# Joining the step sequences of eight experts in a two-layer hybrid backbone kernel

### Which function is being tuned?

```python
def swiglu(h, wg, wu, wd):
    return (jax.nn.silu(h @ wg) * (h @ wu)) @ wd

def moe_swiglu(h, w_router, wg, wu, wd):
    ...
    combine = jnp.sum(jax.nn.one_hot(top_i, N_EXPERTS, dtype=F32) * wts[..., None], axis=-2).astype(h.dtype)
    out = jnp.zeros_like(h)
    for e in range(N_EXPERTS):
        out = out + combine[..., e:e + 1] * swiglu(h, wg[e], wu[e], wd[e])
    return out
```

### Which lines change?

Step 7 of each expert but the last is joined with step 0 of the next: the last expert's two down units follow the four gate and up units there. The function `due` says which block's down product a step finishes, and of which expert. Every step of experts 1 to 7 has six units. The order of the units follows, so SP's loads of the last two down units come after the next expert's first four, and SP's loop becomes expert 0, three times (1,2), (3,4), (5,6), and expert 7. `ye` moves on DVE from step 0 to step 1, and its wait for the last down unit counts four units more. Shown without the part for the overflow experts and without lines that only rename f - 1 to down - 1.

```diff
-        def gu(f):
-            return 6 * f - 2 if f else 0
+        def gu(f, prev):
+            return 6 * f if prev else 6 * f - 2 if f else 0
+
+        def due(i, f, prev):
+            return (i, f) if f else (i + (-1), FB) if prev else (i, 0)
...
                 def hook(f):
                     if prev and f in (0, 1, 2, 3):
-                        back(i - 1 if isinstance(i, int) else i + (-1), 1 - j, f)
+                        back(i + (-1), 1 - j, f)
                     if next_ and f in (2, 3, 4, 5):
                         fetch(i + 1, i + 1, 1 - j, f)
-                body(i, j, u, r, hook)
+                body(i, j, u, r, hook, prev, not next_)
...
             with eng.Fori(0, NEXP // 2 - 1) as i:
                 for j in (1, 2):
-                    at_(i * 2 + j, j % 2, u_moe + j * U_EXP, i * (2 * U_EXP // LOOP))
-            at_(NEXP - 1, 1, u_moe + (NEXP - 1) * U_EXP, 0, next_=False)
+                    at_(i * 2 + j, j % 2, u_moe + j * U_EXP - 2, i * (2 * U_EXP // LOOP))
+            at_(NEXP - 1, 1, u_moe + (NEXP - 1) * U_EXP - 2, 0, next_=False)
...
-                    def expert(e, u, i=0):
+                    def expert(e, u, i=0, prev=True, tail=False):
...
-                        for f in range(FB + 1):
+                        for f in range(FB + tail):
+                            n = u + gu(f, prev)
                             if f < FB:
                                 for w in we:
                                     for h in range(2):
-                                        rows(u, w, 4 * h, 512 * f, i)
-                                        u += 1
-                            if f > 0:
+                                        rows(n, w, 4 * h, 512 * f, i)
+                                        n += 1
+                            d, down = due(e, f, prev)
+                            if down:
+                                wd = A["w_e_down"][0, bass.ds(d, 1)].rearrange("e (f k p) n -> (e f) p k n", p=P, k=2)
                                 for h in range(2):
-                                    load(u, wd[2 * (f - 1) + h], unit(u).rearrange("p (k n) -> p k n", k=2), i)
-                                    u += 1
-
-                    with sp.Fori(0, NEXP // 2) as i:
-                        for j in range(2):
-                            expert(i * 2 + j, u_moe + j * U_EXP, i * (2 * U_EXP // LOOP))
+                                    load(n, wd[2 * (down - 1) + h], unit(n).rearrange("p (k n) -> p k n", k=2), i)
+                                    n += 1
+
+                    expert(0, u_moe, prev=False)
+                    with sp.Fori(0, NEXP // 2 - 1) as i:
+                        for j in (1, 2):
+                            expert(i * 2 + j, u_moe + j * U_EXP - 2, i * (2 * U_EXP // LOOP))
+                    expert(NEXP - 1, u_moe + (NEXP - 1) * U_EXP - 2, tail=True)
...
# ACT, body
-                        for f in range(FB + 1):
-                            n = u + gu(f)
+                        for f in range(FB + tail):
+                            n = u + gu(f, prev)
...
-                            if f:
-                                act.wait_ge(moe_p.sem, moe_p.at("ht%d" % (f - 1), 0, i))
+                            di, down = due(i, f, prev)
+                            if down:
+                                b = (down - 1) % 2
+                                act.wait_ge(moe_p.sem, moe_p.at("ht%d" % (down - 1), 0, di))
...
# PE, body
+                            di, down = due(i, f, prev)
+                            b = (down - 1) % 2
...
-                                if x and f:
-                                    b = (f - 1) % 2
-                                    pe.wait_ge(moe_v.sem, moe_v.at("mu%d" % (f - 1), 0, i))
+                                if x and down:
+                                    pe.wait_ge(moe_v.sem, moe_v.at("mu%d" % (down - 1), 0, di))
...
-                                    if f == 1 and h == 0:
+                                    if down == 1 and h == 0:
                                         pe.wait_ge(post_v.sem, post_v.at("ye", 0, i - 1))
...
# DVE, back and body
-                            dve.wait_ge(unit_used, i * U_EXP + (sp_(u_moe) + U_EXP + WRING))
+                            last = isinstance(i, int) and i >= NEXP - 1
+                            dve.wait_ge(unit_used, i * U_EXP + (sp_(u_moe) + U_EXP + WRING + (0 if last else 4)))
...
                                 for x in range(4):
                                     low(dve, n + x, r)
-                                    if f == 0 and x == 1:
+                                    if f == 1 and x == 1:
                                         hook(0)
```

More of the change, by code:

```diff
@@ L931, in body @@
                                 n += 4
-                            if f:
-                                act.wait_ge(moe_p.sem, moe_p.at("ht%d" % (f - 1), 0, i))
-                                omo.inc(AC(fT[:, (f - 1) % 2, 0].rearrange("p a b -> p (a b)"), ps[:, 2 + (f - 1) % 2, :], ACT.Copy),
-                                        "he%d" % (f - 1))
+                            di, down = due(i, f, prev)
+                            if down:
+                                b = (down - 1) % 2
+                                act.wait_ge(moe_p.sem, moe_p.at("ht%d" % (down - 1), 0, di))
+                                omo.inc(AC(fT[:, b, 0].rearrange("p a b -> p (a b)"), ps[:, 2 + b, :], ACT.Copy), "he%d" % (down - 1))
                                 high(act, n, r)
@@ L1344, in back, with body @@
                             opo.inc(ins, "sc%d" % g)
-                    def body(i, slot, u, r, hook):
+                    def body(i, slot, u, r, hook, prev, tail):
                         pe.wait_ge(pre_v.sem, pre_v.at("gl1", 0, i))
-                        for f in range(FB + 1):
-                            n = u + gu(f)
+                        for f in range(FB + tail):
+                            n = u + gu(f, prev)
+                            di, down = due(i, f, prev)
+                            b = (down - 1) % 2
                             if f < FB:
@@ L1352, in body @@
                             for x in range(2):
-                                if x and f:
-                                    b = (f - 1) % 2
-                                    pe.wait_ge(moe_v.sem, moe_v.at("mu%d" % (f - 1), 0, i))
+                                if x and down:
+                                    pe.wait_ge(moe_v.sem, moe_v.at("mu%d" % (down - 1), 0, di))
                                     for k in range(4):
                                         ins = tr(ps[:, 2 + b, k * P:(k + 1) * P], f_hid[b][:, k * P:(k + 1) * P])
-                                    omo.inc(ins, "ht%d" % (f - 1))
+                                    omo.inc(ins, "ht%d" % (down - 1))
                                 if x and f < FB:
@@ L1364, in body @@
                                     n += 1
-                            if f:
-                                pe.wait_ge(moe_v.sem, moe_v.at("hl%d" % (f - 1), 0, i))
+                            if down:
+                                pe.wait_ge(moe_v.sem, moe_v.at("hl%d" % (down - 1), 0, di))
                                 for h in range(2):
-                                    if f == 1 and h == 0:
+                                    if down == 1 and h == 0:
                                         pe.wait_ge(post_v.sem, post_v.at("ye", 0, i - 1))
                                     prod(n, r, [(ps[:, 4 + n_, :], fT[:, b, 0, 2 * h + k], fT[:, b, 1, 2 * h + k],
-                                                 k * 1024 + n_ * 512, f == 1 and h + k == 0, f == FB and h + k == 2)
+                                                 k * 1024 + n_ * 512, down == 1 and h + k == 0, down == FB and h + k == 2)
                                                 for k in range(2) for n_ in range(2)])
@@ L1919, in body @@
                                     low(dve, n + x, r)
-                                    if f == 0 and x == 1:
+                                    if f == 1 and x == 1:
                                         hook(0)
                                 n += 4
[L1923 to L1926, removed]
+                            if down:
+                                b = (down - 1) % 2
+                                dve.wait_ge(moe_a.sem, moe_a.at("he%d" % (down - 1), 0, di))
+                                omo.inc(TT(fT[:, b, 1].rearrange("p a b -> p (a b)"), ps[:, 2 + b, :],
+                                           fT[:, b, 0].rearrange("p a b -> p (a b)").bitcast(F32), ALU.subtract), "hl%d" % (down - 1))
                                 low(dve, n, r)
```

9 lines of the change are left out of this document (4 added, 5 removed).

### What did one profiled run look like?

The page is one execution under the profiler, slowest core; times in us unless marked ns, Lnnn a source line. Parts: engine busy times, 40 slices in busy tenths (PEclk is TensorE's granted clock), DMA queues, the critical chain, the costliest instruction groups (busy, mean ns, idle before and its releaser), DMA issues.

```text
span 2568.7 us, 33466 instructions
## 1 busy us (share of the span) xinstructions
PE 2298.4 (89%) x11956; PEld 1886.9 (73%) x11956; DVE 1774.8 (69%) x2153; ACT 1185.7 (46%) x1147; POOL 210.1 (8%) x267
## 2 busy tenths in 40 slices
PE   6999888788997899988868699999999998999994
PEld 5988656567997798756557587877777786878782
DVE  6576677564545677677654587888878887878783
ACT  4443111342333454311152376666666666667671
POOL 1020323100001012132210000000000000000000
PEclk8999999898998799999989699999999999999997
DMA  7445332152553554522224199999989898999891
GB/s 252 147 163 164 101 102 69 41 164 98 169 183 132 187 174 151 175 70 69 86 84 137 66 354 333 328 335 329 333 306 336 317 361 300 340 330 342 316 361 69
DMA packets 276942, 537.74 MB, mean 209 GB/s; under 512 B 9420, under 2 KB 89356, under 8 KB 276804
## 3 DMA queue, kind: packets, MB, share of 16 engines
q1 hardware_dynamic: 273124, 526.10, 58.7%
q0 software_dynamic: 3680, 9.80, 1.2%
HBM read 532.19 MB, written 3.67 MB: 209 GB/s over the span
## 4 chain that ended last, share of the span: by engine, by line
PE 70%; issue 14%; DVE 9%; DMA 3%; ACT 3%; POOL 1%; DVEq 0%; ACTq 0%; SPq 0%; POOLq 0%
PE ps L976 31%; PE ps L979 16%; PE ps L1035 6%; PE ps L1132 4%; ACT wsp L422 2%; PE ps L958 2%; DVE wsp L427 2%; DVE dnx L1656 2%; DMA ring<-in_w_e_down 1%; DMA ring<-in_w_ada 1%; PE ps L1162 1%; PE ps L1020 1%; PE ps L1332 1%; PE ps L1343 1%; PE ps L1163 1%
## 5 line engine op out<-in xcount | busy, mean ns | idle before, releaser
L427 DVE TENSOR_TENSOR wsp<-ring,wsp 128x2048 fp32r<-128x2048 f32 x469 | 1062.6, 2288 | 239.2 <-ACT wsp L422 238.0
L422 ACT ACTIVATE wsp<-ring 128x2048 fp32r<-128x2048 f32 x469 | 891.8, 1915 | 361.2 <-PE ps L979 212.0
L976 PE MATMUL ps<-wsp,hT 128*128 128x512 f32 (+1 forms) x3456 | 798.5, 380 | 64.8 <-ACT wsp L422 53.5
L976 PEld LDWEIGHTS ps<-wsp,hT 128*128 128x128 f32 x3456 | 615.6, 194 | 188.3 <-issue 40.1
L979 PE MATMUL ps<-wsp,hT 128*128 128x512 f32 (+1 forms) x1728 | 410.5, 371 | 1.9 <-DVE wsp L427 1.6
L979 PEld LDWEIGHTS ps<-wsp,hT 128*128 128x128 f32 x1728 | 303.5, 190 | 62.0 <-DVE wsp L427 7.6
L976 PE MATMUL ps<-wsp,fT 128*128 128x512 f32 x1072 | 270.6, 397 | 22.0 <-ACT wsp L422 20.6
L976 PEld LDWEIGHTS ps<-wsp,fT 128*128 128x128 f32 x1072 | 204.4, 192 | 66.3 <-issue 22.3
L979 PE MATMUL ps<-wsp,fT 128*128 128x512 f32 x536 | 142.9, 392 | 0.5 <-DVE wsp L427 0.5
L1035 PE MATMUL ps<-hT,wsp 128*128 128x256 f32 x1152 | 143.0, 287 | 0.0
L1035 PEld LDWEIGHTS ps<-hT,wsp 128*128 128x128 f32 x1152 | 142.1, 196 | 0.0
(11 more groups left out here) (268 smaller groups left out, 2066.4 us busy)
## 6 DMA issues: line engine op xcount, KB each, us to landing
ring<-in_w_e_gate SPq DMA_DIRECT2D x112, 1024.0 KB, 7.1
ring<-in_w_e_up SPq DMA_DIRECT2D x112, 1024.0 KB, 7.1
ring<-in_w_e_down SPq DMA_DIRECT2D x112, 1024.0 KB, 6.4
ring<-in_w_in SPq DMA_DIRECT2D x60, 1024.0 KB, 5.4
ring<-in_w_ada SPq DMA_DIRECT2D x48, 1024.0 KB, 5.3
ring<-in_w_ff_gate SPq DMA_DIRECT2D x11, 1024.0 KB, 5.3
ring<-in_w_ff_up SPq DMA_DIRECT2D x11, 1024.0 KB, 5.4
ring<-in_w_ff_down SPq DMA_DIRECT2D x11, 1024.0 KB, 5.6
```

Of the source, the lines that this page charges most:

```text
L422: act.activation(part(u, 0), unit(u), ACT.Copy).then_inc(unit_hi, 1)
L427: dve.tensor_tensor(part(u, 1), unit(u), part(u, 0).bitcast(F32), ALU.subtract).then_inc(unit_lo, 1)
L976: mm(o, (hi, lo)[x], part(u, 0)[:, c:c + wide], start=(first and x == 0), stop=False)
```

### How long did it take before?

| | us |
|---|---|
| median of 3 runs | 2573.05 |
| lowest and highest run | 2571.41, 2574.4 |
| span of the profiled execution | 2568.7 |
| PE busy, share of the span | 2298.4, 89% |
| DVE busy | 1774.8, 69% |
| ACT busy | 1185.7, 46% |

### What was predicted before the run?

PE's instruction stream was taken to bound the experts, apart from stalls at changes of expert. 63.5 - 8.2 (PE's branch) - 1 (SP's loop) - 1 (supply) = 53.3 us gained: median 2520 us, range 2510 to 2540.

### Faster or slower?

The kernel now needs 2.3% less time.

The changed kernel took 2513.95 us (median of 4 runs, 2503.0 to 2517.63), against 2573.31 us before (4 runs, 2571.41 to 2574.4): a ratio of 0.9771, 95% interval 0.9751 to 0.979. Its profiled execution took 2517.63 us and spans 2515.9; the forecast was a span near 2516 and a median of 2520.

A forecast was written before the change was run, and what follows sets the result against it.

The forecast's parts named there:

- The bound and the stalls: Among the experts, PE's instruction stream bounds, apart from two 2.58 us stalls at each change of expert, low clock behind them.
- The 63.5 us: Removed from the seven stretches at changes of expert, 428.2 us before and 364.7 after, if nothing else limits PE.
- A stretch as three full steps, 52.1 us: Each change of expert, from step 6 to the next step 2, takes 16.8 + 16.8 + 18.5 us.
- PE's branch, 8.2 us given back: PE's two loop back edges still cost 2 x (2.4 + 1.7) us, idle time plus low clock.
- forecast 56 to 58: Sign in the changed profile: stretches at PE's two back edges take 56 to 58 us, the others 51 to 53.
- SP's loop, 1 us: Load issues behind SP's two back edges come 3.9 us late; mostly covered, costing 1 us in all.
- The cover: High parts' lead of 2.3 us plus PE's own branch, 2.4, covers SP's 3.9 us late issue; uncovered, 7.8 us.
- Supply, 1 us: DMA supply in plain steps 6 and 0, 12 units in a row: costs 1 us, between 0 and 13.4.
- The upper bound of 2.96 us a unit: Supply pace from expert 0's high parts; without lead loses 1.9 us a change, 13.4 for seven.
- DVE, nothing: Moving `ye` to step 1 brings DVE to 17.5 of PE's 18.5 us; costs 0, range 0 to 1.2 a change.
- Sum: 63.5 less 8.2, 1 and 1 leaves 53.3 us gained: span near 2516, median 2520 us.
- R4: Rival, chance 0.04: slower than before, as the load ring runs without refills at expert boundaries; 29 us slower, 2602.

The follow-up runs named there:

- half the loads: Changed kernel with each expert unit's DMA carrying half its rows, half the expert weights left out: 2508.25 us.
- half the change: Against the changed kernel, step 0 of experts 1 to 7 puts down units between gate and up, SP's loads in order of use: 2545.09 us.
- the second trace: The changed kernel run again with no edit: 2515.84 us.
- the loop written out: Changed kernel with PE's loop over expert pairs written out, other engines keeping their loops: 2509.68 us.
- the shifted kernel: Changed kernel with 210 semaphore instructions ahead of SP's loads of expert 0, moving SP's loop: 2516.63 us.
- the doubled copy: Changed kernel with `ye` copied twice on DVE, first to unused memory: 2515.43 us.
- the first half-change: Down units between gate and up in step 0 on ACT, DVE and PE, but SP's loads issued in the old order, ups first: 2598.48 us.

### Why was the prediction right?

*The bound and the stalls.* Right, and shown from two sides: half the loads leave a stretch at 52.10 us, and half the change brings back one stall for each change of expert at 4.5 us, with some 3.4 left for the other. The prediction read the low clock off the first change, where it followed both stalls; over all seven changes it followed 8 of 14. The 63.5 us weren't touched by that, as they came from whole stretches.

*A stretch as three full steps, 52.1 us.* Measured 52.13 in three, 52.15 and 52.71 in two. This one number, taken from steps that the trace of before already had, carries the forecast.

*PE's branch, 8.2 us given back.* Measured 3.8 + 2.8 = 6.6, and 5.8 in the second trace. Idle time near the forecast 2.4 (2.1 and 2.6 us); the term was too large where it put the low clock behind both: it came behind one in each trace. So the two stretches are 54.2 to 55.9 us, under the forecast 56 to 58. The trace of before had this already: the earlier trace rows show its first back edge, and behind the second the 8 products took 2.09 us, not 3.33:

```profile
2131.42 2.09 PE L976 MATMUL ps<-wsp,hT 128*128 128x512 f32 x8 [2.12 <-ACT wsp L422]
```

With the loop written out all of it was gone.

*SP's loop, 1 us.* The reason was half wrong. SP's branch wasn't slow at all in the changed kernel: 0.3 us instead of 5.0. I had taken it that two back edges stay late, since the loop stayed as long. Where the loop lies decides, as the shifted kernel shows. The Trainium skill ("Runtime: NRT & Kernel Launch", Instruction fetch mechanics) says that an engine other than PE holds two blocks of 256 instructions. The trace has 306 records of SP for one turn of the loop, so by that rule it depends on the place whether the turn lies in two blocks or three; the shifted kernel and the packets of q14 agree. The cover was right where PE doesn't stop: 0 to 1.8 us with the issue 3.2 to 4.1 late. Had SP's branch stayed late, though, PE's own branch might have cost more, as in the shifted kernel, where the stretches took 5 to 6 us more; the prediction had no term for that.

*Supply, 1 us.* Measured under 1: 0.6 in the first stretch. The lead of the high parts stayed between 2 and 3 us at nearly all starts of steps; it fell to 0.8 once, in that stretch. The upper bound of 2.96 us a unit was a little high: ACT didn't wait for DMA each time, its first waits in the earlier trace rows were for PE. The Trainium skill ("DMA: Bandwidth & Descriptors", Specifications) gives 358 GB/s. The trace doesn't agree with it as a limit for this core running alone, as one plain step moved 377 GB/s and a stretch of 52 us 363.

*DVE, nothing.* Right, by the doubled copy. Step 1 of the sixth change carried 16.2 us of DVE work, not 17.5.

*Sum.* 53.3 forecast; 56.1 less in the stretches, 52.8 less in the span, 3.3 us being the parts outside. That the span came out at 2515.9, as forecast to 0.1, is in part luck: the stretches gained 2.8 us more than forecast, and the parts outside, for which there was no term, lost 3.3. The median came out 6 us below 2520 for reasons that aren't the change's: I put 4.4 us around the span, and the profiled execution had 1.7; and that execution was the slowest of the four. R4, the slower side, is borne out as a mechanism only in the first half-change, where the supply was late by SP's own order; the change doesn't do that.

### What carries over to other kernels?

Where a pipeline over blocks drains at the end of each outer item, price the change from one full step that the trace already shows, times the steps that will stand in the drain's place; idle time alone (36 of 56 us here) misses the low clock behind some of the stalls and the short waits behind the others. Move a unit in the queue of every engine that touches it, the load queue first. A loop's back edge has a price on the bounding engine (2.0 to 3.8 us here) and may have one on any other, by where its code lies; write the loop out where that engine has no slack.

### What did the runs show that I had not expected?

A shift of SP's code by 210 instructions took its branch from 0.3 to about 5 us. PE's branch took from 3.4 us (first half-change, loads all but stopped) over 3.9 (half the loads) and 4.4 to 5.8 to 6.4 (SP shifted) for the same jump. A stall of 2.7 us was followed by 1.2 GHz in many cases and not in all: in half the change behind all seven, in the kernel before behind 8 of 14 and behind neither at the sixth change. And loads issued in another order than they are used made the kernel 2% slower than the same work in order (2598 against 2545 us), about as much as the whole change brings.
